# Loading three output weights in 256 KB pieces inside the loops before their use

### What does this kernel compute?

```python
h = jnp.einsum('bsd,dn->bsn', x, w_in[l]) + b_in[l]
c_q, c_kv, k_pe, z_a, u, v, z_b, g_a, g_b = split_columns(h)
y_a = mla_attention(c_q, c_kv, k_pe, cos, sin, ...) * jax.nn.silu(z_a)
y_b = spatial_gating(u, v, ...) * jax.nn.silu(z_b)          # gelu(u) * (tril(w_s) @ layer_norm(gelu(v)) + b_s)
merged = (jax.nn.sigmoid(g_a) * jnp.einsum('bsc,cd->bsd', y_a, w_oa[l])
          + jax.nn.sigmoid(g_b) * jnp.einsum('bsc,cd->bsd', y_b, w_ob[l]))
x = layer_norm(DN_ALPHA * x + jnp.einsum('bsd,de->bse', merged, w_out[l]), ln_g[l], ln_b[l])
```

### What was edited?

The loads and casts of w_oa and w_ob are moved into the 16 steps of the SGU loop, and those of w_out into the first 17 iterations of the merge loop. Each is cut into 16 pieces of [128, 512] (256 KB). A piece is staged in the one tile rdn instead of T0 to T2, and cast on ScalarE one step after its load was issued.

```diff
--- before.py
+++ after.py
@@ -713,6 +713,24 @@
         CSETS = [dict(ub=Q(0, 0), sq=Q(0, 1), sg=Q(0, 2), zb=Q(0, 3), mt=Q(1, 0), thz=Q(1, 1)),
                  dict(ub=Q(1, 2), sq=Q(1, 3), sg=Q(2, 0), zb=Q(2, 1), mt=Q(2, 2), thz=Q(2, 3))]
         pair_slots = {}
+        w_oa_v = w_oa.rearrange("(c p) n -> p c n", p=128)
+        w_ob_v = w_ob.rearrange("(c p) n -> p c n", p=128)
+        pre_pieces = []
+        for kc in range(4):
+            for hf in range(2):
+                pre_pieces.append((WB[:, kc * 1024 + hf * 512:kc * 1024 + (hf + 1) * 512], w_oa_v[:, kc, hf * 512:(hf + 1) * 512], 0.5))
+        for kc in range(4):
+            for hf in range(2):
+                pre_pieces.append((WB[:, 4096 + kc * 1024 + hf * 512:4096 + kc * 1024 + (hf + 1) * 512],
+                                   w_ob_v[:, kc, hf * 512:(hf + 1) * 512], 0.25))
+
+        def piece_dma(i, pieces):
+            dst, src, mul = pieces[i]
+            S.dma("rdn", [(rdn[:, :], src)], writes=["rdn"])
+
+        def piece_cast(i, pieces, keys):
+            dst, src, mul = pieces[i]
+            CAST("act", dst, rdn[:, :], ["rdn"], keys, mul)
         CS3 = CSETS + [None]
 
         def pset(it):
@@ -728,6 +746,7 @@
             (ub, kub), (sq, ksq), (sg, ksg), (zb, kzb), (mt, kmt), (thz, kthz) = pset(it)
             e = it % 2
             bu, bz = e, 2 + e
+            piece_dma(it, pre_pieces)
             stage1(su, tc, bu)
             stage1(sz, tc, bz)
             ACT(ub, ps[bu][:, :], AF.Identity, [PK[bu], "bias"], kub, bias=bm[:, ju:ju + 1])
@@ -741,6 +760,7 @@
         def pB(it):
             p, tc = divmod(it, NT)
             (ub, kub), (sq, ksq), (sg, ksg), (zb, kzb), (mt, kmt), (thz, kthz) = pset(it)
+            piece_cast(it, pre_pieces, ["WB"])
             for half in range(2):
                 cc0 = tc * 4 + 2 * half
                 bank = 4 + 2 * (it % 2) + half
@@ -766,16 +786,13 @@
 
         woa = WB[:, 0:4096].rearrange("p (c n) -> p c n", c=4)
         wob = WB[:, 4096:8192].rearrange("p (c n) -> p c n", c=4)
-        w_oa_v = w_oa.rearrange("(c p) n -> p c n", p=128)
-        w_ob_v = w_ob.rearrange("(c p) n -> p c n", p=128)
-        for half in range(2):
-            load_w(WB[:, half * 2048:(half + 1) * 2048], w_oa_v[:, half * 2:(half + 1) * 2, :], 2048, ["WB"], mul=0.5)
-            load_w(WB[:, 4096 + half * 2048:4096 + (half + 1) * 2048], w_ob_v[:, half * 2:(half + 1) * 2, :], 2048, ["WB"], mul=0.25)
         wOut = bufB[:, 0:8192].rearrange("p (c n) -> p c n", c=8)
         w_out_v = w_out.rearrange("(c p) n -> p c n", p=128)
-        for q4 in range(4):
-            load_w(bufB[:, q4 * 2048:(q4 + 1) * 2048], w_out_v[:, q4 * 2:(q4 + 1) * 2, :], 2048,
-                   vpk(q4 * 2048, (q4 + 1) * 2048), mul=0.5)
+        out_pieces = []
+        for kc in range(8):
+            for hf in range(2):
+                out_pieces.append((bufB[:, kc * 1024 + hf * 512:kc * 1024 + (hf + 1) * 512], w_out_v[:, kc, hf * 512:(hf + 1) * 512], 0.5))
+        d_it = [0]
         for m in range(8):
             sa = stream_chunk(16 + m)
             sb_ = stream_chunk(24 + m)
@@ -783,6 +800,14 @@
             SBt = T[1]
             for tc in range(NT):
                 tsl = slice(tc * TC, (tc + 1) * TC)
+                di = d_it[0]
+                d_it[0] += 1
+                if 1 <= di <= 16:
+                    dst_, _, _ = out_pieces[di - 1]
+                    o0 = (di - 1) * 512
+                    piece_cast(di - 1, out_pieces, vpk(o0, o0 + 512))
+                if di < 16:
+                    piece_dma(di, out_pieces)
                 stage1(sa, tc, 0)
                 ACT(SA[:, tsl], ps[0][:, :], AF.Tanh, [PK[0], "bmh"], TK(0, (tc,)), bias=bmh[:, 16 + m:17 + m], scale=0.5)
                 stage1(sb_, tc, 1)
```

### What does the profiler show before the change?

How to read it: one execution, slowest core, us unless ns; L and a number is a source line. 1 busy time by engine, 2 the same in 40 slices (tenths; PEclk the granted TensorE clock), 3 DMA queues, 4 the chain that set the end, 5 groups by cost and what they waited for, 6 DMA issues and landing times.

```text
span 1070.8 us, 10483 instructions; the slowest of 8 cores (1061.3 to 1070.8 us)
## 1 busy us (share of the span) xinstructions
PE 659.8 (62%) x2818; PEld 275.8 (26%) x2818; DVE 641.9 (60%) x861; ACT 413.5 (39%) x702; POOL 44.0 (4%) x88
## 2 busy tenths in 40 slices
PE   0086671676867767767365165660599889995552
PEld 0032220222323323322121022330234334342220
DVE  4844352369768777777648677762234343347776
ACT  2154462165655655647423244443322222221111
POOL 0400000000000000000012200000000000001110
PEclk9998776799989889889779588885699999999995
DMA  6442004000000000000030101106511111235421
GB/s 175 127 136 62 0 1 124 23 1 1 1 21 1 1 1 1 1 1 0 17 101 2 34 15 30 40 1 208 184 40 40 40 40 46 73 119 183 152 96 79
DMA packets 46888, 59.34 MB, mean 55 GB/s; under 512 B 2640, under 2 KB 32976, under 8 KB 46800
## 3 DMA queue, kind: packets, MB, share of 16 engines
q1 hardware_dynamic: 46832, 58.69, 18.0%
HBM read 50.29 MB, written 8.39 MB: 55 GB/s over the span
## 4 chain that ended last, share of the span: by engine, by line
PE 40%; DVE 27%; issue 12%; DMA 8%; ACT 7%; POOL 3%; SPq 1%; DVEq 1%; ACTq 0%; POOLq 0%
PE ps L260 40%; DVE T L243 8%; DVE T L246 8%; DVE rdn L252 4%; ACT T L234 3%; ACT PT L234 2%; DMA wst<-w_main 2%; POOL small L246 1%; SPq L102 1%; DVE small L700 1%; DMA T<-w_v 1%; DVE T L249 1%; DMA T<-w_main 1%; POOL small L238 1%; ACT bufA L234 1%
## 5 line engine op out<-in xcount | busy, mean ns | idle before, releaser
L260 PE MATMUL ps<-xTb,wbf 128*128 128x512 bf16 x896 | 228.0, 411 | 145.1 <-DVE wbf L249 140.8
L260 PEld LDWEIGHTS ps<-xTb,wbf 128*128 128x128 bf16 x896 | 92.1, 104 | 269.2 <-issue 185.2
L234 ACT ACTIVATE PT<-ps 128x512 bf16<-128x512 f32 (+3 forms) x320 | 149.2, 534 | 31.4 <-PE ps L260 30.2
L260 PE MATMUL ps<-PT,bufB 128*128 128x512 bf16 (+3 forms) x320 | 112.3, 361 | 70.9 <-ACT PT L234 69.6
L243 DVE SCALAR_TENSOR_TENSOR T<-T,ps 128x512 f32<-128x512 f32 x64 | 44.0, 688 | 113.6 <-ACT T L234 93.4
L234 ACT ACTIVATE T<-ps,bmh 128x512 f32<-128x512 f32 x80 | 55.2, 690 | 147.1 <-PE ps L260 147.1
L252 DVE RECIPROCAL rdn<-T 64x512 f32<-64x512 f32 x32 | 107.1, 3347 | 6.5 <-ACT T L234 5.6
L260 PE MATMUL ps<-T,bufA 96*128 96x512 bf16 (+3 forms) x320 | 108.1, 361 | 0.0
L234 ACT ACTIVATE T<-ps,bm 128x512 f32<-128x512 f32 x80 | 53.3, 688 | 121.9 <-PE ps L260 112.8
L260 PE MATMUL ps<-bufB,bufA 128*128 128x512 bf16 x256 | 60.1, 392 | 37.8 <-DVE T L243 37.8
L243 DVE SCALAR_TENSOR_TENSOR T<-T 128x512 f32<-128x512 f32 x80 | 53.1, 689 | 26.8 <-ACT T L234 26.3
(11 more groups left out here) (82 smaller groups left out, 764.9 us busy)
## 6 DMA issues: line engine op xcount, KB each, us to landing
wst<-w_main SPq DMA_DIRECT2D x28, 512.0 KB, 5.3
wst<-xT SPq DMA_DIRECT2D x16, 512.0 KB, 4.7
xTb<-x SPq DMA_DIRECT2D x16, 512.0 KB, 4.7
out<-T SPq DMA_DIRECT2D x16, 512.0 KB, 2.9
T<-w_out SPq DMA_DIRECT2D x4, 1024.0 KB, 7.5
T<-w_main SPq DMA_DIRECT2D x2, 1024.0 KB, 8.5
T<-w_v SPq DMA_DIRECT2D x2, 1024.0 KB, 9.6
T<-w_oa SPq DMA_DIRECT2D x2, 1024.0 KB, 9.1
```

What stands on the lines that cost most here:

```text
L234: S.op("act", lambda e: e.activation(**kw), reads, writes)
L260: fns.append(lambda e, o=o, l=l, r=r, s0=s0, s1=s1: e.matmul(o, lhsT=l, rhs=r, start=s0, stop=s1))
```

### How long did it take before?

| | |
|---|---|
| time, median of 3 runs | 1075.87 us (lowest 1074.08) |
| profiled execution | 1072.63 us, span of its slowest core 1070.8 us |
| TensorE matmuls busy | 659.8 us (62%) |
| VectorE busy | 641.9 us (60%) |
| ScalarE busy | 413.5 us (39%) |
| TensorE in 720 to 758 us | 0.00 us busy, granted clock 0.50 from 724 us on |

### Faster or slower?

Change in run time: -2.7%.

The kernel took 1045.87 us (median of 10 runs) against 1075.79 us for the kernel before, a ratio of 0.973 with a 95% interval of 0.9709 to 0.9752: 29.9 us less. In two of the ten runs of each kernel the cores of one or both dies ran some per cent longer at a lower granted clock; the medians are over all runs, the ratio is over the other eight, whose medians, 1074.9 and 1045.5 us, are 29.4 us apart. The result lies inside the range of the prediction and 2 us under its likeliest case.

What follows compares the result with a forecast made beforehand. The prediction took the kernel to be bound, between the SGU and merge loops, by a refill that nothing overlaps. Saving 29 us there, less 2 us for late wst loads and contention, gave 27 us off and 1048 us, range 1041 to 1057.

Steps and rivals of the forecast that it cites:

- likeliest case: Whole kernel: 1048 us predicted, with a chance of 0.80 of being faster by over 2%.
- The 29 us for the refill: Between the loops: wbf cast directly follows VectorE's SGU work, matmuls start near 732 instead of 761.5, saving 29 us.
- The casts on ScalarE are free: SGU step: a cast of about 0.65 us fits ScalarE's idle 0.57 and 1.98 us; VectorE keeps the pace.
- The 2 us for late wst loads: Merge loop: wst loads queue behind the last piece, 5.3 us against 5.8; with contention, 2 us off the saving.
- Why the wst loads waited: Before the merge loop: wst loads stand behind w_out loads in SyncE's queue, which wait for the T tiles.

### Why was the prediction right?

**The main cause.** Between the SGU loop and the merge loop of the kernel before nothing but loads and casts ran: eight 1 MB loads through three staging tiles that the SGU loop held until its end, then the wst loads. TensorE stood still for 43.4 us there, the end of VectorE's SGU work included. With the loads moved into the loops it stands still for 13.7 us (both on core 1), a difference of 29.7 us, and the kernel's time fell by 29.9 us (1075.79 to 1045.87 us). Moving w_oa and w_ob alone gave 1062.17 us, moving w_out alone 1059.31 us: each half takes its own share of the refill, and only both together also take the wst load of some 8 us off the chain.

**The 29 us for the refill.** The step was: the wbf cast can follow VectorE's last SGU instruction, so the matmuls start 29 us earlier. It held. The first wst loads were issued at 718.64 us and took 5.5 us, so they had landed before the cast at 728.97 us. From the start of VectorE's last SGU instruction to the first matmul of the merge loop it took 31.11 us before and 1.45 us after on the same core.

**The casts on ScalarE are free.** The step was: in an SGU step a cast of about 0.65 us fits into ScalarE's idle time, 0.57 us before its first pass and 1.98 us before the Tanh, and VectorE keeps the pace. It held: the cast took 0.61 us and filled the shorter of the two gaps, and VectorE's SGU step stayed at 5.6 us. With all pieces, loads and casts, left out, the SGU loop and the merge loop together took 309.7 us, against 309.5 us with them and 340.9 us in the kernel before.

**The 2 us for late wst loads.** This term of the sum was mis-sized: it measured zero. The step was that the wst loads of the next column block queue behind a piece and would about fit, with 5.3 us to landing against 5.8 us of one iteration; for that and for contention 2 us came off. They did fit, but not for this reason. The chain of the kernel after, core 1, at such a boundary (start, length, what):

```profile
771.50 5.80 DMA wst<-w_main
777.35 0.19 issue
777.54 0.70 DVE wbf L249
778.24 0.14 issue
778.37 15.59 PE ps L260 x64
```

Two lines of VectorE from the same place, and the same two from a boundary of the kernel before:

```profile
776.93 0.69 DVE L246 TENSOR_TENSOR bufA<-T 128x512 bf16<-128x512 f32 x1
777.54 1.29 DVE L249 CAST wbf<-wst 128x1024 bf16<-128x1024 f32 x2
...
833.95 0.69 DVE L246 TENSOR_TENSOR bufA<-T 128x512 bf16<-128x512 f32 x1
834.56 1.29 DVE L249 CAST wbf<-wst 128x1024 bf16<-128x1024 f32 x2
```

The load took 5.80 us and an undisturbed iteration only 5.18 us (765.44 to 770.62 us), so by the forecast's own comparison it would have been late. It is also on the chain, which looks like a cost. But it landed at 777.30, and VectorE's last instruction of the block began only at 776.93 and held the cast until 777.54, in the same 0.61 us as at boundaries of the kernel before. The block lasted 778.37 - 755.08 = 23.29 us, as undisturbed blocks of the kernel before did (812.10 to 835.39 us). A tie on the chain is not a delay: the load had until VectorE's end of the block, not only one iteration. The margin here is only some 0.24 us, so a slower load would have begun to cost, and that the term came out at zero is partly luck.

**Why the wst loads waited.** The forecast said that they stand behind the big loads in SyncE's queue. That is so, but it was only a part: with the first pair issued ahead of the big loads and nothing else moved, the kernel took 1070.57 us, 5 us less than before. TensorE then does 16 matmuls, waits 11.8 us for the casts of w_oa and w_ob, does eight more and waits 9.1 us for the merge loop's first Tanh, which stands behind the refill's casts on ScalarE and writes one of the tiles that the refill stages in. The order alone was not enough. No run takes only the staging tiles or only the casts out of the way, so how the rest divides between them is not shown.

**Piece size.** The page "DMA: Bandwidth & Descriptors" of the Trainium skill (section "Measured (HBM→SBUF, 128 partitions, SWDGE, issued from GpSimd)") advises batches of at least 1 MiB for three quarters of the peak rate. The loads here are issued by SyncE, not by GpSimd, but the direction agrees with the rows: a 256 KB piece took 2.8 us to land, where a quarter of a 1 MB load's 7.5 us would be 1.9 us. Here it costs nothing, since from its issue to its cast a piece has 4.9 us in the SGU loop (712.55 to 717.47 us) and 4.5 us in the merge loop (770.49 to 774.97 us), and ScalarE did not wait for it.

### What carries over to other kernels?

Look for stretches where TensorE and VectorE are idle and only loads and casts run. An overlap can give back their length, up to the point where another engine's own work sets the end; here that left 13.7 of 43.4 us. To move into the loop before, a load needs a staging tile that this loop does not use, and its cast an engine with idle time in every step. Here small pieces then cost nothing, although they use the DMA less well. Reordering a queue alone gave little (5 of 30 us) while the tiles and the casts still stood in the way, and moving half of the loads left the next load on the chain.

### What did the runs show of the hardware?

On core 1 of the kernel after TensorE still idles for 13.7 us ahead of the merge loop, and the granted clock was 0.51 from 720 to 730 us, 0.68 from 730 to 736 us and 0.97 from 736 to 790 us; 0.51 is the lower of its two levels, 1.2 GHz. The first 16 matmuls of the merge loop took 5.60 us, and 3.62 us once the clock was up. After the three times longer wait of the kernel before the same 16 took 6.09 us on this core; over the six cores whose rows list all 16 together it was 5.2 to 6.3 us before and 5.5 to 5.6 us after. So a wait of a third of the length gave back the wait, but not the slow restart.

The later boundaries of the merge loop, each with a wait of 2.41 us, show the same two speeds: at most of them the first 16 matmuls take 3.61 us, at some 5.1 to 5.3 us. From the second column block to the output projection the kernel before has three such slow starts on six of its eight cores and takes 165.3 to 165.4 us there, while the kernel after has two on every core and takes 163.7 us. That 1.6 us is no part of the refill, and no step of the forecast foresaw it.
